# Second layer's experts: three of sixteen items in rooms of 64 slots, tokens stationary on column halves, two of them placed between the widest

**Profiler page.** One profiled execution on the slowest core, in us unless ns is written; L12 is line 12 of the kernel. 1 busy time (PEld: TensorE's weight loads), 2 busy tenths in 40 slices (PEclk: granted clock), 3 DMA queues, 4 the chain that ended last, 5 costly groups with the idle time before them and its releaser, 6 DMA issues. The chain is left out here.

```text
span 4147.1 us, 54748 instructions
## 1 busy us (share of the span) xinstructions
PE 3825.9 (92%) x22892; PEld 2940.4 (71%) x22892; DVE 1238.4 (30%) x3160; ACT 764.7 (18%) x1684; POOL 405.7 (10%) x396
## 2 busy tenths in 40 slices
PE   6999999997899999999779999999795999999995
PEld 3666766644767999997546666666544899997883
DVE  3333333413211111211245555555514111111113
ACT  2222333400000000000023333333300000000001
POOL 3000000033000000000121111111032000000003
PEclk8999999997899999999879999999896999999997
DMA  5459300113634567789530000000104655679995
GB/s 160 166 215 336 113 25 20 52 42 107 215 120 141 183 222 249 262 270 309 193 109 11 16 16 16 16 16 6 46 28 158 201 176 189 209 259 308 314 308 188
DMA packets 448425, 621.04 MB, mean 150 GB/s; under 512 B 25720, under 2 KB 343544, under 8 KB 441920
## 3 DMA queue, kind: packets, MB, share of 16 engines
q1 hardware_dynamic: 420360, 514.31, 37.7%
q0 software_dynamic: 20080, 75.70, 5.0%
q10 hardware_dynamic: 7752, 27.59, 1.8%
HBM read 548.07 MB, written 69.87 MB: 149 GB/s over the span
## 5 line engine op out<-in xcount | busy, mean ns | idle before, releaser
L1712 PE MATMUL ps<-item_xT,expert_ring 128*128 128x128 f32 (+9 forms) x8192 | 1169.0, 306 | 1.1 <-DVE item_xT L1789 1.1
L1712 PEld LDWEIGHTS ps<-item_xT,expert_ring 128*128 128x128 f32 x8192 | 1115.1, 191 | 57.2 <-issue 5.7
L1745 PE MATMUL ps<-item_aT,expert_ring 128*128 128x144 f32 (+8 forms) x2304 | 408.9, 333 | 0.0
L1824 DVE TENSOR_TENSOR item_aT<-item_silu,ps 128x128 f32<-128x128 f32 (+9 forms) x256 | 83.8, 327 | 1067.2 <-ACT item_silu L1766 1067.2
L1745 PEld LDWEIGHTS ps<-item_aT,expert_ring 128*128 128x128 f32 x2304 | 359.8, 193 | 24.9 <-issue 1.6
L1766 ACT ACTIVATE item_silu<-ps 128x128 f32<-128x128 f32 (+9 forms) x256 | 79.1, 309 | 1297.2 <-PE ps L1712 1297.2
L369 PE MATMUL ps<-hT,oT 128*128 128x512 f32 x576 | 254.5, 602 | 1.4 <-PEq L974 0.7
L724 PE MATMUL ps<-hT,w_group 128*128 128x512 f32 (+1 forms) x704 | 254.7, 515 | 0.4 <-PEq L289 0.4
L1066 PE MATMUL ps<-hT,w_group 128*128 128x512 f32 (+1 forms) x576 | 232.4, 546 | 0.5 <-PEq L289 0.5
L1662 POOL DMA_INDIRECT gathered<-h_rows,slot_tokens x49 | 50.5, 1031 | 1640.4 <-PE ps L1695 1634.6
L369 PEld LDWEIGHTS ps<-hT,oT 128*128 128x128 f32 x576 | 110.2, 193 | 136.6 <-issue 136.6
(11 more groups left out here) (232 smaller groups left out, 3836.5 us busy)
## 6 DMA issues: line engine op xcount, KB each, us to landing
expert_ring<-in_expert_w_gate SPq DMA_DIRECT2D x128, 1024.0 KB, 5.2
expert_ring<-in_expert_w_up SPq DMA_DIRECT2D x128, 1024.0 KB, 7.9
expert_ring<-in_expert_w_down SPq DMA_DIRECT2D x64, 2048.0 KB, 9.8
oT<-in_mod_w SPq DMA_DIRECT2D x40, 1024.0 KB, 6.4
slot_out<-rows POOLq DMA_DIRECT2D x8, 4096.0 KB, 43.7
w_group<-in_w_qkv SPq DMA_DIRECT2D x48, 512.0 KB, 3.8
slot_out<-item_y ACTq DMA_DIRECT2D x35, 512.0 KB, 7.5
h_rows<-hr SPq DMA_DIRECT2D x18, 512.0 KB, 2.6
```

What stands on the lines that cost most here:

```text
L1712: m = nc.tensor.matmul(gub(j, b, w), ring[:, b // 2, k, w * 256 + (b % 2) * P:w * 256 + (b % 2 + 1) * P], xT[:, k, 0:C], start=k == 0, sto ...
L1745: m = nc.tensor.matmul(yb(j, d), ring[:, 4 + d // 4, f, (d % 4) * P:(d % 4 + 1) * P], aT[:, f, 0:C], start=f == 0, stop=f == FB - 1)
L1824: nc.vector.tensor_tensor(aT[:, b, 0:C], sg[:, b % 2, 0:C], gub(j, b, 1), ALU.mult).then_inc(s_a, 1)
```

**Timings so far.**

| | before |
|---|---|
| median of 3 runs | 4148.83 us (4144.68 to 4151.59) |
| the profiled execution's own time | 4148.92 us |
| its span in the trace | 4147.1 us |
| TensorE matmuls busy (PE) | 3825.9 us, 92% of the span |
| weight loads busy (PEld) | 2940.4 us, 71% |
| VectorE (DVE) / ScalarE (ACT) busy | 1238.4 us, 30% / 764.7 us, 18% |
| granted TensorE clock, mean | 0.954 |
| DMA, mean over the span | 150 GB/s |

**Task.**

```python
def grouped_moe(h, router_w, router_b, w_gate, w_up, w_down):
    scores = jax.nn.sigmoid(h @ router_w)          # 16 experts in 4 groups
    ...                                            # best group, top 2 in it
    expert = group[:, None] * EXPERTS_PER_GROUP + local
    gate = jnp.take_along_axis(scores, expert, axis=-1)
    gate = gate / jnp.sum(gate, axis=-1, keepdims=True)
    flat_e = expert.reshape(-1)
    order = jnp.argsort(flat_e)
    tok = order // TOP_K
    sizes = jnp.bincount(flat_e, length=N_EXPERTS)
    xs = h[tok]
    a = lax.ragged_dot(xs, w_gate, sizes)          # 1024 -> 1024, an expert's own weights
    u = lax.ragged_dot(xs, w_up, sizes)
    y = lax.ragged_dot(jax.nn.silu(a) * u, w_down, sizes)
    y = y * gate.reshape(-1)[order][:, None]
    return jnp.zeros_like(h).at[tok].add(y)
```

**Change tried.** In the second layer the two lowest fixed ranks (13 and 14) and the items of the loop get rooms of 64 slots instead of 128. The fixed items run in the order 0, 1, 13, 2, 14, 3, ... 12, with the loop behind them. An item of 64 slots is computed in a new way: the 64 token columns are the stationary operand for gate, up and down, and 512 columns of weights move. Two such products, with the same stationary columns and different weights, fill the left and the right half of the array's columns and write the two halves of the PSUM partitions. Hidden rows are turned by four transposes. An item stores its two column halves by two DMAs. Slots stay 128 apart, so the routing spreads the slots of the loop's items; it also copies the gates to both partition halves by two matmuls. The diff, cut to its core (the constants and some waits are left out):

```diff
 ROOMS = ((160, 320, 304, 240, 208, 160, 160, 144, 144, 144, 144, 128, 128, 128, 128),
-         (144, 272, 224, 208, 208, 176, 144, 128, 128, 128, 128, 128, 128, 128, 128))
+         (144, 272, 224, 208, 208, 176, 144, 128, 128, 128, 128, 128, 128, 64, 64))
+NARROW = 64
 FIXED = NE - 1
-REST = P
+REST = (P, NARROW)
+RANKS = (tuple(range(FIXED)), (0, 1, 13, 2, 14, *range(3, 13)))
+ITEMS = tuple(tuple(r[n] for n in o) for r, o in zip(ROOMS, RANKS))
+BLOCKS0 = tuple([sum(-(-m // P) for m in r[:n]) for n in range(NE)] for r in ITEMS)
 SLOT0 = tuple([n * P for n in b] for b in BLOCKS0)
-RESTS = tuple(2 * TILES[l] * P // REST + NE for l in range(2))
-SLOTS = tuple(SLOT0[l][FIXED] + (RESTS[l] + 1) * REST for l in range(2))
+RESTS = tuple(2 * TILES[l] * P // REST[l] + NE for l in range(2))
+SLOTS = tuple(SLOT0[l][FIXED] + (RESTS[l] + 1) * P for l in range(2))
 NBLOCKS = tuple(n // P for n in SLOTS)
 ROOM_MAX = max(max(r) for r in ROOMS)
 LAM_INIT = 0.8 - 0.6 * math.exp(-0.3 * (2 - 1))
 ...
@@ -1400,15 +1406,18 @@
+                past, pastf = sb(c, "rt_past", [P, 2 * T], I32), r("rt_pastf", 2 * T)
+                s_twice = sem(c, "rt_gates_twice")
+                TWICE = bank(7, 0, NB)
 ...
@@ -1495,7 +1504,7 @@
                     ch.then(v.tensor_reduce(rank[:, :], c3, AX.X, ALU.add))
                     iota = con[:, C_IOTA:C_IOTA + NE]
-                    ch.then(v.tensor_tensor(c3, inner(rank[:, :]), outer(iota), ALU.is_equal))
+                    ch.then(v.tensor_tensor(c3, inner(rank[:, :]), outer(con[:, C_RANK + l * NE:C_RANK + (l + 1) * NE]), ALU.is_equal))
                     ch.then(v.tensor_tensor(c3, c3, inner(iota), ALU.mult))
                     ch.then(v.tensor_reduce(order[:, :], c3, AX.X, ALU.add))
 ...
                     ch.then(v.tensor_tensor(tot[:, :], count, room[:, :], ALU.subtract))
-                    ch.then(v.tensor_scalar(tot[:, :], tot[:, :], 1.0 / REST, 1.0, ALU.mult, ALU.add))
+                    ch.then(v.tensor_scalar(tot[:, :], tot[:, :], 1.0 / REST[l], 1.0, ALU.mult, ALU.add))
 ...
                     ch.then(v.tensor_tensor(base[:, :], src[:, :], nch[:, :], ALU.subtract))
-                    ch.then(v.tensor_scalar(base[:, :], base[:, :], float(REST), float(SLOT0[l][FIXED]), ALU.mult, ALU.add))
+                    ch.then(v.tensor_scalar(base[:, :], base[:, :], float(REST[l]), float(SLOT0[l][FIXED]), ALU.mult, ALU.add))
 ...
@@ -1531,6 +1540,13 @@
                     for i, oh in enumerate((oh1, oh2)):
                         ch.then(v.tensor_tensor(t16[:, :], pos[:, :], oh[:, :], ALU.mult))
                         ch.then(v.tensor_reduce(slotf[:, i * T:(i + 1) * T], TE(t16), AX.X, ALU.add))
+                    if REST[l] < P:
+
+                        ch.then(v.tensor_scalar(past[:, :], slotf[:, :], -float(SLOT0[l][FIXED]), 0.0, ALU.add, ALU.max))
+                        ch.then(v.tensor_scalar(past[:, :], past[:, :], 6, None, ALU.logical_shift_right))
+                        ch.then(v.tensor_copy(pastf[:, :], past[:, :]))
+                        ch.then(v.scalar_tensor_tensor(out=slotf[:, :], in0=pastf[:, :], scalar=float(P - NARROW), in1=slotf[:, :], op0=ALU.mult, op1=ALU.add))
+                    for i in range(2):
                         ch.then(v.tensor_copy(slots[:, 0:T, i], slotf[:, i * T:(i + 1) * T]))
 ...
@@ -1554,8 +1570,12 @@
                     dve.wait_ge(s_inv, 1)
                     v.tensor_copy(token[:, :], TOK).then_inc(s_idx, 1)
                     ch.then(v.tensor_copy(gate[:, 0, :], GX))
+                    CH_GATE[0] = ch.n
                     if l == 0:
                         ch.then(v.tensor_copy(gate[:, 1, :], GC))
+                    else:
+                        dve.wait_ge(s_twice, 1)
+                        ch.then(v.tensor_copy(gate[:, 1, :], TWICE))
                     ch.then(v.tensor_scalar(nitem[:, :], src[:, NE - 1:NE], float(FIXED), None, ALU.add))
 ...
                     m.then_inc(s_inv, 1)
+                    if l == 1:
+
+                        pe.wait_ge(s_ch, CH_GATE[0])
+                        for h in range(2):
+                            m = nc.tensor.matmul(TWICE[h * NARROW:(h + 1) * NARROW, :], ident[:, 0:NARROW], gate[:, 0, :], start=True, stop=True)
+                            if h:
+                                m.then_inc(s_twice, 1)
 ...
-            room = lambda j: ROOMS[l][j] if isinstance(j, int) and j < FIXED else REST
-            slot = lambda j: SLOT0[l][j] if isinstance(j, int) and j < FIXED else j * REST + (SLOT0[l][FIXED] - FIXED * REST)
+            room = lambda j: ITEMS[l][j] if isinstance(j, int) and j < FIXED else REST[l]
+            slot = lambda j: SLOT0[l][j] if isinstance(j, int) and j < FIXED else j * P + (SLOT0[l][FIXED] - FIXED * P)
+            narrow = lambda j: room(j) == NARROW
 ...
             moved = before([16 * len(blocks(j)) for j in range(FIXED)], 16)
+            stored = before([16 * (2 if narrow(j) else len(blocks(j))) for j in range(FIXED)], 32 if REST[l] == NARROW else 16)
+            narrows = before([int(narrow(j)) for j in range(FIXED)], int(REST[l] == NARROW))
+            OLD = FIXED if REST[l] == NARROW else 0
+            OLD_ST = 32 * OLD
 ...
+                s_hid, s_ht, s_pg = sem(c, "hidden_rows"), sem(c, "hidden_transposed"), sem(c, "rows_waited")
+                hidb = lambda n: bank((3, 5)[n], 0, 2 * P)
 ...
                 @block.tensor
                 def _(pe):
                     n = count(pe)
+                    if OLD:
+                        pe.sem_inc(s_ht, 2 * OLD)
                     pe.sem_inc(s_gu, 8)
                     pe.sem_inc(s_y, 8)
-                    def transposes(j):
+                    def transposes(j, behind_narrow=False):
                         pe.wait_ge(s_xg, moved(j + 1))
+                        if not isinstance(j, int):
+                            pe.sem_inc(s_pg, 1)
                         m = per_round(j)
-                        if not isinstance(j, int) or j:
+                        if (not isinstance(j, int) or j) and not behind_narrow:
                             pe.wait_ge(s_a, j * 8 - 1)
                         for r in range(KD // m):
                             if r >= 2:
                                 pe.wait_ge(s_xT, turned(j) + r - 1)
+                                if not isinstance(j, int) and narrow(j):
+                                    pe.sem_inc(s_pg, 1)
                             for k in range(r * m, (r + 1) * m):
                                 o = (k % m) * 256
                                 for b, (r0, r1) in enumerate(blocks(j)):
                                     t = nc.tensor.transpose(xtb(r)[:, o + r0:o + r1], xg[0:r1 - r0, b, k * P:(k + 1) * P], ident[0:r1 - r0, 0:r1 - r0])
                             t.then_inc(s_xt, 1)
+                    def hidden(j, n):
+                        pe.wait_ge(s_hid, 2 * OLD + narrows(j) * 2 + n + 1)
+                        for i in range(2):
+                            m = nc.tensor.transpose(hidb(n)[:, i * P:(i + 1) * P], yT[:, n, i * P:(i + 1) * P], ident)
+                        m.then_inc(s_ht, 1)
+
+                    def narrow_item(j):
+
+                        side = lambda h: slice(h * NARROW, (h + 1) * NARROW)
+                        pe.wait_ge(s_xT, turned(j + 1))
+                        for n in range(2):
+                            for h in range(2):
+                                pe.wait_ge(p_in[2 * n + h], j * 32 + 32)
+                            for k in range(KD):
+                                for h in range(2):
+                                    m = nc.tensor.matmul(bank(2 * n)[side(h)], xT[:, k, 0:NARROW], ring[:, 2 * n + h, k, :],
+                                                         start=k == 0, stop=k == KD - 1)
+                                    if k == KD - 1:
+                                        m.then_inc(s_gu, 2)
+
+                        pe.wait_ge(s_yr, j * 2)
+                        hidden(j, 0)
+                        transposes(j + 1, behind_narrow=True)
+                        hidden(j, 1)
+                        pe.wait_ge(s_a, j * 8 + 8)
+                        for h in range(2):
+                            pe.wait_ge(p_in[4 + h], j * 16 + 16)
+                        for f in range(FB):
+                            for h in range(2):
+                                m = nc.tensor.matmul(bank(4)[side(h)], aT[:, f, 0:NARROW], ring[:, 4 + h, f, :],
+                                                     start=f == 0, stop=f == FB - 1)
+                                if f == FB - 1:
+                                    m.then_inc(s_y, 4)
+
                     def item(j):
+                        if narrow(j):
+                            return narrow_item(j)
                         C = room(j)
 ...
                 @block.scalar
                 def _(act):
                     n = count(act)
+                    if OLD:
```

(71 more changed lines are left out.)

**Predicted.** The prediction took TensorE as the bound where the change acts: 17 us saved an item, 51 us for three, less some 2 us of longer routing, leaves 49 us. It forecast 4100 us, range 4087 to 4120.

**Effect.** Faster: a run takes 1.3% less time than it did.

| | after | before |
|---|---|---|
| median | 4093.14 us (4090.60 to 4097.02, 4 runs) | 4149.70 us (4144.68 to 4151.59, 4 runs) |
| ratio, 95% interval | 0.9866 [0.9849, 0.9883] | |
| profiled execution: time, span | 4090.60 us, 4088.6 us | 4148.92 us, 4147.1 us |

The kernel became 56.6 us faster (4149.70 - 4093.14), 1.4%. The predicted 4100 us were 7 us too many; the range, 4087 to 4120 us, holds the time.

The account below looks back on a forecast made before the run.

Parts of the forecast that it names:

- TensorE sets the pace where the change acts: Second layer's 128-slot items: TensorE is the bound, busy 45.41 of 46 us, with DMA share 0.94 beside it.
- products on column halves overlap: Narrow items' gate, up and down: 48 products take 20.9 us with full overlap, 24 us with the loss of the quarters.
- without the overlap nothing would be gained: Narrow items: 48 products one after another, 0.87 us each, would take 41.7 us, so no gain.
- the loss that products on quarters of the columns show: Narrow items' products: four sharing the array run 3.5 times as fast, not 4, giving 24 us instead of 20.9.
- 51 us predicted for three items: Second layer's three narrow items: 27 us each, 17 us saved an item, 51 us for three.
- a narrow item in the row of 128-slot items would only wait for weights: Second layer's item order: DMA share is 0.94 among 128-slot items, 0.47 during the 272-slot item, so narrow goes behind wide.
- the routing gets about 2 us longer: Routing: four small DVE steps and a copy by way of TensorE add some 2 us, leaving 49 us saved.
- an expert of the three might hold over 64 tokens and bring another item: End of second layer, strongest counter-case: one further item gives some 4140 us, two about 4180 us; no separate chance given.

**Why the prediction was right.**

The kernel gained 56.6 us because three experts' items went from 44.2 us (132.6/3) to 25.3 us (75.9/3), and they did so because two products on different halves of TensorE's columns run at the same time: 0.218 us an instruction, where one with all 128 columns takes 0.435.

- That TensorE sets the pace where the change acts: right. TensorE waits for no weights in or behind the first two narrow items, and the 56.7 us that the three items saved are the kernel's 56.6. The smaller room isn't the cause: with rooms of 64 slots, in the new order, but with the weights stationary as before, the kernel took 4146.37 us, 0.9996 [0.9986, 1.0006] of the time before. Gate and up stayed at 28.70 us with 64 columns moving, where they took 28.75 with 128.
- That products on column halves overlap, read off from products on quarters and halves in the attention and modulation code, and that without the overlap nothing would be gained: right, and the overlap is better than assumed. The prediction took 24 us for the 48 products, with the loss that products on quarters of the columns show (3.5 times as fast, not 4), and some 4 us for what stands between gate/up and down; it then took 27 us an item, where its own two terms give 28. The trace has 13.89 + 7.02 = 20.91 us, two at a time without loss, 4.1 us between them, and 25.0 us an item. So the loss is the term that was mis-sized: 51 us predicted for three items, 56.7 measured. That alternation is what does it was shown by order alone: with eight products of one half ahead of eight of the other the kernel took 4134.05 us, with groups of four 4110.0 us (one run), with product by product 4093.14 us.
- The Trainium skill, "TensorEngine Tiling (Array Packing)", section "Performance Considerations", advises just this exchange where the moving side has 64 columns or fewer: swap the operands and tile the columns by two; its table in "Theoretical Speedup" gives up to 2 times. The trace agrees: 0.218 us an instruction against 0.435, 2.0 times.
- That a narrow item in the row of 128-slot items would only wait for weights, since DMA stood at 0.94 there, and so needs a wide one before it: right that the place matters, wrong on which item waits (of the last one it said itself that no weights are loaded behind it). With the three narrow items at the end, by rank, the kernel took 4109.58 us. The first of them, behind a 128-slot item, found its weights and took 25.5 us; the second and third, behind narrow ones, took 36.0 and 32.0, with 14.9 us of waits for weights. In the changed kernel the last narrow item stands behind a 128-slot item as well, found its weights, and took 26.0 us. So it is the item behind a narrow one that pays, and the wide item there, which needs its weights piece by piece as the prediction said, did not wait. The new places are worth 16.4 us; whether the item ahead of a narrow one has to be wide no run took apart.
- That the routing gets about 2 us longer, by four small VectorE steps and a copy by way of TensorE: the sum is right, in part by luck. From the first step behind the ranks' places to the slot tokens it takes 14.6 us (3183.41 to 3197.97), where it took 12.6 (3185.18 to 3197.74). Of these 2.0 us the four steps are 0.8; another 0.8 is six steps on a table of blocks that grew from 448 to 576 columns (0.76 us each in place of 0.62), which the prediction didn't name; the wait for TensorE behind them is 0.4 longer. The copy comes only behind the slot tokens. The first gather and its transposes then happened to come 1.5 us sooner, so that the first expert's product starts only 0.5 us later by this count; no run took this shift apart.
- That an expert of the three might hold over 64 tokens and bring another item: it didn't. The trace after has one item behind the fixed ones, as before. No row of the trace before shows how many tokens these experts hold, so that they fit was a guess that came true.

**What to carry to other kernels.**

When few rows meet wide weights, narrowing the moving operand from 128 columns to 64 saved nothing here (28.70 us against 28.75); make the few rows the stationary operand, and let two products with different weights fill the two column halves. Issue them alternately, one by one: here the order alone was worth 41 us of 57. The item behind one made shorter than the next weights take to arrive pays for it: put one there that takes its weights slowly, or nothing; three short ones in a row gave back 16 us.

**What the runs showed of the hardware.**

The overlap of products on different column halves isn't only between direct neighbours, but it doesn't reach far: at each change of half about 1.66 us of the new group ran beside the end of the old, four instructions at 0.43 us. The four instructions are worked out from the run with eight products of one half ahead of eight of the other, which has three changes of half in gate/up: its 64 instructions took 22.70 us, where they would take 27.7 without overlap (an estimate, from 13.95 us for 32 that all write the same half and 0.43 us for each further one), and 27.7 - 22.70 is 3 x 1.66 us. With groups of four products, seven changes, 27.7 - 7 x 1.66 = 16.1 us were expected and 16.06 measured; with a change at every product the overlap is complete, 13.95 us. The Trainium skill, "TensorE: Matmul & The Clock Gate", section "Part 3: Packing small matmuls — row/col tiling", says that matmuls start and end strictly in program order. By that, a product of the new half could start only beside the very last one of the old half, and a change would bring 0.43 us; the runs show 1.66 us, and the measurement decides. How the engine does this no run shows.

The narrow item of the loop took 8.78 us for down, where the fixed ones took 7.02. The windows of the kernel after for down in the first narrow item and in the loop's (length, busy us of PE, PEld, DVE, ACT, POOL with instructions, granted clock, DMA share, GB/s):

```profile
3378.34:3385.36 7.02, 7.02 (x33) 2.20 (x33) 0.00 (x0) 0.00 (x0) 0.63 (x1) 1.00 1.09 288
...
4028.39:4037.17 8.78, 8.78 (x32) 3.12 (x32) 0.00 (x0) 0.00 (x0) 0.00 (x0) 0.81 0.01 2
```

The granted clock was 0.81 there against 1.00, so part of that stretch ran at 1.2 GHz and the rest at 2.4. Ahead of it TensorE had done only short transposes with waits of 0.81 and 0.78 us between them; in the fixed items the transposes in that place are of 128 rows, and the clock stayed at 1.00. With the three narrow items at the end, where the next item's transposes have 64 rows too, down of the first also took 8.78 us; but down of the second, behind the same transposes, took 7.09, so they alone don't bring it, and what does stays open. It costs 1.8 us.
